# Conv half loaded ahead of a phase border, modulation blocks moved, output norm spread over three engines

**Trace summary.** How to read it: one execution, slowest core, us unless ns; L and a number is a source line. 1 busy time by engine, 2 the same in 40 slices (tenths; PEclk the granted TensorE clock), 3 DMA queues, 4 the chain that set the end, 5 groups by cost and what they waited for, 6 DMA issues and landing times.

```text
span 4227.7 us, 44103 instructions
## 1 busy us (share of the span) xinstructions
PE 3712.0 (88%) x17841; PEld 3041.7 (72%) x17841; DVE 2006.7 (47%) x3446; ACT 1223.1 (29%) x1866; POOL 299.7 (7%) x374
## 2 busy tenths in 40 slices
PE   6799998898758999999999688758886789999998
PEld 5677877777546788888877576557775668877876
DVE  5654343434564542233333566456666444445542
ACT  3143233233233232232232333212221222223321
POOL 1000000100000000000000000033440000000000
PEclk9899898899879999999999799879997889999999
DMA  3511111111233543343333221221112322234222
GB/s 110 92 53 63 45 48 46 52 61 44 97 125 133 184 146 128 125 139 120 130 104 100 105 72 56 85 74 35 33 38 87 118 92 83 90 110 126 93 95 75
DMA packets 147918, 382.03 MB, mean 90 GB/s; under 512 B 46734, under 2 KB 49539, under 8 KB 147716
## 3 DMA queue, kind: packets, MB, share of 16 engines
q1 hardware_dynamic: 125204, 305.07, 21.8%
q0 software_dynamic: 22512, 74.14, 6.0%
HBM read 325.07 MB, written 54.07 MB: 90 GB/s over the span
## 4 chain that ended last, share of the span: by engine, by line
PE 53%; DVE 11%; DMA 4%; ACT 3%; issue 2%; POOL 1%; POOLq 0%; SPq 0%; DVEq 0%; ACTq 0%
PE bank L1898 33%; PE bank L1979 12%; PE bank L1903 4%; DMA scratch_x<-x 1%; DVE acc L2594 1%; PE bank L1909 1%; DVE prod L2705 1%; DVE wlo L2346 1%; DMA x<-scratch_x 1%; ACT whi L2115 1%; DMA conv<-scratch_conv 1%; DVE X L2708 0%; PE bank L1995 0%; PE bank L1994 0%; PE bank L1993 0%
## 5 line engine op out<-in xcount | busy, mean ns | idle before, releaser
L2346 DVE TENSOR_TENSOR wlo<-raw,whi 128x1024 fp32r<-128x1024 f32 (+1 forms) x421 | 503.9, 1202 | 940.0 <-ACT whi L2115 937.9
L1898 PE MATMUL bank<-half_hi,whi 128*128 128x512 f32 x1672 | 668.3, 400 | 11.6 <-DVE x L2518 7.2
L1898 PE MATMUL bank<-half_hi,wlo 128*128 128x512 f32 x1672 | 664.6, 398 | 0.0
L1898 PE MATMUL bank<-half_lo,whi 128*128 128x512 f32 x1672 | 663.6, 397 | 0.0
L2115 ACT ACTIVATE whi<-raw 128x1024 fp32r<-128x1024 f32 (+1 forms) x421 | 433.4, 1035 | 574.0 <-PE bank L1979 272.5
L1898 PE MATMUL bank<-h_hi,whi 128*128 128x512 f32 x1032 | 421.0, 408 | 3.0 <-DVE h_lo L2472 1.6
L1898 PE MATMUL bank<-h_hi,wlo 128*128 128x512 f32 x1032 | 412.7, 400 | 0.0
L1898 PE MATMUL bank<-h_lo,whi 128*128 128x512 f32 x1032 | 412.1, 399 | 0.0
L1898 PEld LDWEIGHTS bank<-half_hi,whi 128*128 128x128 f32 x1672 | 316.7, 189 | 86.1 <-issue 9.6
L1898 PEld LDWEIGHTS bank<-half_lo,whi 128*128 128x128 f32 x1672 | 316.8, 189 | 74.8 <-issue 0.5
L1898 PEld LDWEIGHTS bank<-half_hi,wlo 128*128 128x128 f32 x1672 | 315.9, 189 | 72.7
(11 more groups left out here) (378 smaller groups left out, 5421.5 us busy)
## 6 DMA issues: line engine op xcount, KB each, us to landing
raw<-in_t_ffn_in_dram SPq DMA_DIRECT2D x88, 512.0 KB, 4.5
raw<-in_t_up_dram SPq DMA_DIRECT2D x88, 512.0 KB, 3.5
raw<-in_t_mod_dram SPq DMA_DIRECT2D x48, 512.0 KB, 3.6
raw<-in_t_ffn_out_dram SPq DMA_DIRECT2D x44, 512.0 KB, 3.6
raw<-in_t_down_dram SPq DMA_DIRECT2D x44, 512.0 KB, 3.5
raw<-in_t_glu_dram SPq DMA_DIRECT2D x32, 512.0 KB, 3.6
raw<-in_t_qk_dram SPq DMA_DIRECT2D x24, 512.0 KB, 3.5
scratch_x<-x POOLq DMA_DIRECT2D x24, 512.0 KB, 4.5
```

Source lines behind the costliest of these rows:

```text
L1898: done = pe.matmul(out, lhsT, rhs, start=n == 0, stop=n == len(terms) - 1)
L2346: dve.tensor_tensor(st.lo, st.raw, st.hi.bitcast(F32), ALU.subtract).then_inc(sems["weight_dve"], 1)
```

**Starting point.**

| what | value |
|---|---|
| median of 3 runs | 4231.28 us (4222.26 to 4236.55) |
| profiled execution | 4229.51 us, span 4227.7 us |
| PE, DVE, ACT, POOL busy | 3712.0, 2006.7, 1223.1, 299.7 us |
| 1128 to 1147 us (border of the first mix) | PE busy 0.00 of 19 us |
| 1560 to 1900 us (first feed-forward) | PE busy 339.41 of 340 us, granted clock 1.00 |
| 2760 to 2780 us (start of the delta rule) | PE busy 3.37 of 20 us |
| 3200 to 3240 us (second mix, output norm) | PE busy 16.22, DVE 28.09 of 40 us |
| load of a modulation block, 512 KB | 3.6 us from issue to landing, x48 |

**Task.**

```python
# first block
y_attn = dilated_attention_mixer(...)            # group outputs merged with softmax weights over 3 groups
u = lax.conv_general_dilated(u, w_dw, ...) + b_dw      # causal depthwise conv, 31 taps
u = jax.nn.silu(layer_norm(u, g_ln, b_ln))             # needs the mean over channels
y_conv = u @ w_conv_out + b_conv_out
merged = jax.nn.sigmoid(z_ga) * y_attn + jax.nn.sigmoid(z_gc) * y_conv
x = x + rms_norm(merged @ w_mix_out, g_post_mix)
x = x + rms_norm(swiglu_ffn(rms_norm(x, g_pre_ffn), w_ffn_in, w_ffn_out), g_post_ffn)

# second block
m = silu(c) @ w_mod + b_mod                      # 1024 x 6144: sh1, sc1, gt1, sh2, sc2, gt2; same for c_ctx
hx = rms_norm_2(x, g_pre_mix) * (1 + sc1) + sh1
...                                              # q, k, v, short conv, gated delta rule both ways: o
o = rms_norm_2(o, o_norm) * silu(z)              # per head of 128
y = concat([o, pool_out]) @ w_out
x = x + gt1 * rms_norm_2(y, g_post_mix)
hx = rms_norm_2(x, g_pre_ffn) * (1 + sc2) + sh2
x = x + gt2 * rms_norm_2(conv_glu_ffn(hx, ...), g_post_ffn)
```

**Modification.** The output of the convolution for the first half of the tokens and the attention sums of its first tile get places of their own and are loaded before the border, as soon as the last attention has read its values and the stores are done. The last 16 modulation blocks leave the first feed-forward: eight stand in the delta rule before its streams, eight behind the first gate row of the second mix. In the output norm ScalarE squares, and POOL multiplies the gate row by the norm's factors, while VectorE keeps the sums, the root's reciprocal and two products. The diff, with context cut:

```diff
@@ -680,6 +680,7 @@
         self.u_stored = self.total("out_u0", "out_u1")
+        self.attention_read = v_free
@@ -803,6 +804,23 @@
+    def first_mix_loads(self, floor):
+        s, at, work = self.scratch, self.cursor, 4 * (4 * D) + 64
+        self.cursor = floor + work + 2 * 4 * KD * (HALF + 2) + 4 * (4 * 4 * HALF)
+        early_at = [self.cursor]
+        self.conv_early = self.place("conv_early", [P, KD, HALF])
+        self.cursor += 4 * KD * HALF
+        early_at.append(self.cursor)
+        self.sums = self.place("sums", [P, NG, NH, HD + 2])
+        self.early_at = early_at + [self.cursor]
+        self.add("conv_load", src=s["conv"].rearrange("j p t -> p j t")[:, :, 0:HALF], dst=self.conv_early[:, :, :],
+                 free=latest(self.attention_read), stored=self.conv_stored)
+        self.conv_landed = self.count("in_conv", 16)
+        self.add("sums_load", loads=[(self.sums[:, g, :, :], s["sums"][g, 0:P, :].rearrange("p (h w) -> p h w", h=NH))
+                                     for g in range(NG)], stored=latest(self.u_stored, self.conv_stored))
+        self.sums_landed = self.count("in_sums", 48)
+        self.cursor = at
     def first_mix_outputs(self, free):
@@ -812,13 +830,16 @@
         self.cursor = end - KD * (HALF + 2) * 4
-        conv = self.place("conv", [P, KD, HALF + 2])
+        conv_late = self.place("conv", [P, KD, HALF + 2])
         assert self.cursor == end
...
         oT = [(self.place(f"oT{h}_hi", [P, 4, HALF], F32R), self.place(f"oT{h}_lo", [P, 4, HALF], F32R)) for h in range(2)]
+        assert self.cursor == self.early_at[0], (self.cursor, self.early_at)
         merged = (self.place("m_hi", [P, KD, HALF], F32R), self.place("m_lo", [P, KD, HALF], F32R))
-        sums = self.place("sums", [P, NG, NH, HD + 2])
+        assert self.cursor == self.early_at[1]
+        sums = self.sums
+        self.cursor = self.early_at[2]
         msum = self.place("msum", [P, 2, NG, NH])
@@ -831,10 +852,11 @@
                 tok = slice(half * HALF + t * P, half * HALF + (t + 1) * P)
+                if half or t:
+                    self.add("sums_load", loads=[(sums[:, g, :, :], s["sums"][g, tok, :].rearrange("p (h w) -> p h w", h=NH))
+                                                 for g in range(NG)], stored=latest(self.u_stored, merge_free[0]))
                 one = self.add("merge_max", "merge", act=1, dve=3, sums=sums, msum=msum, free=merge_free[0],
-                               loads=[(sums[:, g, :, :], s["sums"][g, tok, :].rearrange("p (h w) -> p h w", h=NH))
-                                      for g in range(NG)],
-                               stored=self.u_stored, landed=self.count("in_sums", 48))
+                               landed=self.sums_landed if half == t == 0 else self.count("in_sums", 48))
                 yield
@@ -848,10 +870,12 @@
         def conv_norm(half, u_free, ready):
-            u_free = latest(u_free)
-            self.add("conv_load", src=s["conv"].rearrange("j p t -> p j t")[:, :, half * HALF:(half + 1) * HALF],
-                     dst=conv[:, :, 0:HALF], free=u_free, stored=self.conv_stored)
-            landed = self.count("in_conv", 16)
+            u_free, conv, landed = latest(u_free), self.conv_early, self.conv_landed
+            if half:
+                conv = conv_late
+                self.add("conv_load", src=s["conv"].rearrange("j p t -> p j t")[:, :, half * HALF:(half + 1) * HALF],
+                         dst=conv[:, :, 0:HALF], free=u_free, stored=self.conv_stored)
+                landed = self.count("in_conv", 16)
             yield
@@ -882,7 +906,7 @@
         self.streams = [[merge(1, oT_ready[1])]]
-        m_free = latest(free)
+        m_free = latest(free, u_ready[0])
         self.next_ready = []
@@ -1626,10 +1650,13 @@
                 next(work)
+        while self.mods < 5 * KD:
+            self.modulate()
         self.streams = [[turning], [making], [solving]] + [[prepare(d, t) for t in order[d]] for d in range(2)] + \
...
         self.finish_background()
+        self.ffn_gain_ready = self.modulated_gain(self.ffn_gain, self.v_g_pre_ffn_2, 4, 1)
         self.o_ready = latest(*o_ready.values())
@@ -1647,6 +1674,10 @@
             yield from self.modulated_row(gain, spread, a["g_post_mix_2"], 2, free, gain_ready)
+            while self.mods < 6 * KD:
+                self.modulate()
+                if self.mods % 2:
+                    yield
             yield from self.modulated_row(self.post, spread, a["g_post_ffn_2"], 5,
@@ -1658,8 +1689,10 @@
         sq, stat = self.place("osq", [P, DW]), self.place("ost", [P, DH])
+        sq_free = []
         def rows(half, ready):
+            nonlocal sq_free
             hi, lo = mix[half]
@@ -1671,13 +1704,15 @@
                 i, zr, z_free = z.next()
-                st = self.add("onorm", "onorm", act=1, dve=7, o=o, o3=o.rearrange("p (h d) -> p h d", h=DH), sq=sq[:, :],
+                st = self.add("onorm", "onorm", act=2, dve=5, pool=1, o=o, o3=o.rearrange("p (h d) -> p h d", h=DH), sq=sq[:, :],
                               sq3=sq[:, :].rearrange("p (h d) -> p h d", h=DH), stat=stat[:, :], norm_landed=norm_landed,
                               root=stat[:, :].unsqueeze(2).to_broadcast([P, DH, P]), zr=zr[:, :], z_free=z_free,
+                              zr3=zr[:, :].rearrange("p (h d) -> p h d", h=DH), sq_free=sq_free,
                               norm=norm[:, :].unsqueeze(1).to_broadcast([P, DH, P]), sem=f"in_zrow{i}",
...
                 z.free[i] = [st.dve_done]
+                sq_free = [("onorm_dve", st.dve + 1)]
                 yield
@@ -1727,8 +1762,8 @@
             sp.dma_start(st.x, st.src).then_inc(sems[st.sem], 16)
-        elif kind == "merge_max":
-            for token in latest(st.free, st.stored):
+        elif kind == "sums_load":
+            for token in st.stored:
                 w.wait_ge(*token)
@@ -1808,6 +1843,10 @@
                 pool.dma_start(tile, src).then_inc(sems[st.sem], 16)
+        elif kind == "onorm":
+            w.wait_ge(*st.norm_landed)
+            w.wait_ge(*st.landed)
+            pool.tensor_tensor(st.zr3, st.zr3, st.norm, ALU.mult).then_inc(sems["onorm_pool"], 1)
         elif kind == "v_ones":
@@ -2330,7 +2369,10 @@
         elif kind == "onorm":
-            w.wait_ge("onorm_dve", st.dve + 3)
+            for token in latest(st.ready, st.sq_free):
+                w.wait_ge(*token)
+            act.activation(st.sq, st.o, ACT.Square).then_inc(sems["onorm_act"], 1)
+            w.wait_ge("onorm_dve", st.dve + 2)
             act.activation(st.stat, st.stat, ACT.Sqrt).then_inc(sems["onorm_act"], 1)
@@ -2762,22 +2804,16 @@
             done = sems["onorm_dve"]
-            for token in st.ready:
-                w.wait_ge(*token)
-            dve.tensor_tensor(st.sq, st.o, st.o, ALU.mult).then_inc(done, 1)
+            w.wait_ge("onorm_act", st.act + 1)
+            dve.tensor_reduce(st.stat, st.sq3, AX.X, ALU.add).then_inc(done, 1)
             w.wait_ge("onorm_dve", st.dve + 1)
-            dve.tensor_reduce(st.stat, st.sq3, AX.X, ALU.add).then_inc(done, 1)
-            w.wait_ge("onorm_dve", st.dve + 2)
             dve.tensor_scalar(st.stat, st.stat, 1.0 / P, RMS_EPS, ALU.mult, ALU.add).then_inc(done, 1)
-            w.wait_ge("onorm_act", st.act + 1)
+            w.wait_ge("onorm_act", st.act + 2)
             dve.reciprocal(st.stat, st.stat).then_inc(done, 1)
+            w.wait_ge("onorm_dve", st.dve + 3)
+            dve.tensor_tensor(st.o3, st.o3, st.root, ALU.mult).then_inc(done, 1)
+            w.wait_ge("onorm_pool", st.pool + 1)
             w.wait_ge("onorm_dve", st.dve + 4)
-            dve.tensor_tensor(st.o3, st.o3, st.root, ALU.mult).then_inc(done, 1)
-            w.wait_ge(*st.norm_landed)
-            w.wait_ge("onorm_dve", st.dve + 5)
-            dve.tensor_tensor(st.o3, st.o3, st.norm, ALU.mult).then_inc(done, 1)
-            w.wait_ge(*st.landed)
-            w.wait_ge("onorm_dve", st.dve + 6)
             dve.tensor_tensor(st.o, st.o, st.zr, ALU.mult).then_inc(done, 1)
@@ -2896,7 +2932,7 @@
     plan += column_blocks(a["t_glu"], name, [(GA0, GC0)[slot] - GLU0 + j * P])
-    mods = [("mod", a["t_mod"][j].rearrange("p (k n) -> p k n", k=KD), KD, P, False) for j in range(6 * KD)]
+    mods = mod_blocks(a)[:4 * KD]
     for _ in range(2):
@@ -2907,6 +2943,11 @@
+def mod_blocks(a):
+    return [("mod", a["t_mod"][j].rearrange("p (k n) -> p k n", k=KD), KD, P, False) for j in range(6 * KD)]
 def second_plan(a):
@@ -2916,6 +2957,7 @@
     plan += row_blocks(a["t_z"], "z", 0, KD)
+    plan += mod_blocks(a)[4 * KD:]
     for _ in range(2):
@@ -2943,6 +2985,7 @@
     p.first_mix_projections()
+    p.first_mix_loads(floor)
     free = p.begin_phase(floor)
@@ -2951,7 +2994,6 @@
         p.mix_gain_ready = p.modulated_gain(p.mix_gain, p.v_g_pre_mix_2, 1, 2)
-        p.ffn_gain_ready = p.modulated_gain(p.ffn_gain, p.v_g_pre_ffn_2, 4, 1)
         p.next_ready = []
```

**Effect.** The edit hardly moved the run time (+0.19%).

The changed kernel takes 4240.07 us (median of 15 runs, 4236.07 to 4252.13) against 4232.94 us before (15 runs): a ratio of 1.0019, 95% interval 1.0012 to 1.0027. The forecast was 4206 us and faster; it is 7 us slower. The profiled execution has a span of 4238.2 us.

A forecast was written before the change was run, and what follows sets the result against it. Each place had its own limit: an idle TensorE at the border, a busy one in the feed-forward, three raw buffers and SyncE's queue in the new places. -15 -29 +12 +7 = -25 us gave 4206 us, range 4190 to 4222.

The forecast's parts named there:

- four terms: Border -15 us, first feed-forward -29, delta rule +12, last eight blocks with the output norm +7: sum -25 us.
- The early conv half: First border: asking early takes away the 12.29 us landing and overlaps about 4 us of mean matmuls with the drain: -15 us.
- the output norm: Second mix: VectorE loses the square and gate-row product in eight tiles, -11 us at most, some returning as ScalarE waits.
- The worth of leaving the feed-forward: First feed-forward, TensorE busy 339.41 of 340 us: 16 blocks of 1.84 us leave, -29 us.
- The price of the new places: Delta rule +12 us; before w_out, a start some 13 us later, through three raw buffers.
- Eight blocks in the delta rule cost 12 us: Before the streams: five fetches, 3.6 us each, delay the next q and k load; idle TensorE hides some: +12 us.
- The last eight make w_out start 13 us later: Ahead of w_out: same buffer ring, w_out's blocks no longer loaded and split in advance; with the output norm's gain, +7 us.
- The rival named: Both new places: 3.6 us per block without overlap, about 29 and 22 us, 4238 us; slower 0.05, within 0.3% 0.13.

**Why the prediction was wrong: the sixteen blocks cost 40 us where they went and gave 15 where they left.**

The main cause of the outcome is the move of the sixteen modulation blocks. With them back in the first feed-forward and the rest of the change kept, the kernel took 4214.5 us, 18 us faster than before (ratio 0.9956, 0.9941 to 0.9971); with them moved, 4240.1 us. With the blocks left out altogether it took 4200.0 us. So they cost 40.1 us in the delta rule and the second mix, and their absence from the feed-forward gave 14.6 us.

The forecast's sum has four terms, and two of them failed. The early conv half and the output norm were put at -15 and about -6 us, and together they measured -18.0. The worth of leaving the feed-forward was put at -29 and measured -14.6. The price of the new places was put at 12 + 13 and measured 40.1. These two misses are 14 and 15 us.

Point by point:

- **The conv half ahead of the border is worth 15 us.** (Its two parts, 12.29 us and about 4, add up to 16.3.) Right at the place: the conv_out matmuls behind the border started 14.1 us earlier, since the mean matmuls (7.11 us) ran during the drain. By the first matmul of the feed-forward 9.8 us were left in the changed kernel, and 5.9 us in the one with the blocks back. Where the rest went between them was not isolated.

- **A block takes 1.84 us of a busy TensorE, so 16 leaving give 29 us.** The step that failed takes the shrinkage of one stretch for that of the end. The stretches of gate and up matmuls did shrink by 28.1 us. But the down projection between the halves grew from 127.6 to 134.2 us. It did so in all kernels whose first half ends without modulation blocks (132.7 to 134.2 us in five), and in none where it ends with them (127.6 us in three). The trace shows ScalarE held for 8.7 us by a split that waits for a block still in use on TensorE; the squares of the residual come behind it and TensorE then waits 3.5 us for a bank. Another 1.7 us are the wait before the down projection, 2.27 us instead of 0.59, and 1.5 us its first 48 matmuls, 12.98 us instead of 11.44. A modulation block isn't split, and with one among the blocks fetched ahead there is a split buffer to spare; that reading of the wait is from the program and was not tried by itself. So 21.5 us are left of the 28.1. Of the 7 us from there to the 14.6, 3.3 are only that the two profiled runs lie off their medians; the rest is spread over later stages and was not isolated.

- **Eight blocks in the delta rule cost 12 us: five loads of 3.6 us hold up the next load of q and k, and some of it hides where TensorE is nearly idle.** They cost 17.6 us. The mechanism named is real: with all loads kept and only an eighth of the matmuls, the stage was still 16.8 us longer than without the blocks. The term was too small, since less of it hides. And a second limit was put at nothing, TensorE's own time for the blocks: with all matmuls and no loads the stage was 13.6 us longer, and eight blocks took 24.3 us there. In the feed-forward a block takes 1.8 us at a granted clock of 1.00; here five took 17.2 us, 3.4 us each, at 0.50. With half of the matmuls and no loads the stage took 466.4 us, the same as without the blocks (466.2), so at half the time they fit into the hole.

- **The last eight make w_out start 13 us later, and the output norm gives back at most 11 us, +7 us together.** That leaves 6 us to the norm, and it gave more: a tile every 6.25 us instead of 7.34, and the stretch of its eight tiles 8.4 us shorter with the blocks back (52.3 against 60.7 us). But the last eight blocks cost 23.0 us before w_out instead of 13, and here TensorE's own time is the larger part: 21.2 us with all matmuls and no loads, 14.0 us with all loads and an eighth of the matmuls. The last five blocks stand end to end for 16.87 us with w_out behind them in TensorE's order. Then w_out waits until VectorE has spread the gain row, 3.3 us, and the matmuls that turn the row take 3.8. Moving these eight costs 20.6 us net, moving the other eight 5.0 us net.

- **The rival named, one load at a time at 3.6 us a block in both places, for 4238 us.** Its time came within 2 us of the measured one by luck. It had 29 us in the delta rule, where 17.6 were paid, and 28 before w_out (22 with the norm's -6 in it), where 23.0 were; and it kept the 29 us for leaving the feed-forward, of which 14.6 came, so its errors cancel. Its pace was near too, at 3.4 us a block, but the loads did not set that pace: with no loads at all the last five blocks took the same 16.87 us. The loads matter in another way. With only an eighth of the matmuls and all loads kept, the kernel still took 4227.1 us, 27 over the kernel without the blocks; with all matmuls and no loads, 4229.1 us, 29 over. Each is enough by itself to hold up what follows (the next load of q and k behind the fetches in SyncE's queue, the spread behind w_out's splits in VectorE's), and since they run beside each other the two cost 40 us and not 56. Removing either alone gives back 11 to 13 us.

On the clock, the traces show this much. In the delta rule TensorE idled 9.8 us, turned q and k for 3 us, and began the blocks at a granted clock of 1.00; after some 3 us of them it was at 0.50, with TensorE's records busy throughout, and so it stayed for the other five. In the second mix the blocks ran at 0.50 from first to last. In the feed-forward the same instructions among 512-column matmuls ran at 1.00. So an idle stretch just ahead is not the whole reason for the low clock; what in this stream lets it fall was not isolated. The Trainium skill, in "TensorE: Matmul & The Clock Gate", section "What's actually happening", says that the low level is the default and that activity releases it. The rise to 1.00 during the turns of q and k agrees; but under the blocks the clock fell, and in the second mix it was not released while they ran, with TensorE busy in 17.0 of 17.0 us at 0.50. The same page, section "LDWEIGHTS (loading the stationary operand)", gives a weight load's time as its columns over 1.2 in ns, by which 128 columns are an estimate of 107 ns. The block has 16 such loads, so 1.76 us by the shrinkage of the feed-forward is 110 ns each, which agrees; 3.4 us at the low clock is 213 ns each, which does not.

**What to carry to other kernels.**

A piece of work that costs 1.8 us inside a dense stretch of matmuls can cost 3.4 us in a hole, as here, where the granted clock was 0.50: price it by rows of the place it goes to, and check every limit of that place, since the loads alone (27 us) or the matmuls alone (29 us) would have made most of the loss. When it moves, list what stands behind it in every in-order queue (the next load in SyncE's, the next split and spread in VectorE's), and every condition that names all banks, and not only the engine that does it. And work that never shows as a wait may still be what lets a ring of buffers run ahead; what its removal gives is read at the next border, not in its own stretch.

**What the runs showed of the hardware that was not expected.**

128x2 matmuls with a weight load each, back to back for 17 us, left the granted clock at 0.50 (2753 to 2771 us and 3229 to 3247 us), with records that show TensorE busy all the time. Where such a stream began at a granted clock of 1.00 (2738.4 us, and 2733.7 us in the kernel without loads), the clock fell to 0.50 within some 4 us, again with busy records. The mean record of such a weight load was 333 ns at 0.50, where they were spaced 213 ns. Concurrent 512 KB loads at 155 GB/s did not lengthen the stream: five blocks took 16.87 us with them and 16.87 us in the kernel without, where the DMA engines moved 1 GB/s.
